# Attention values in two column tiles with a turned result, and second passes of 64 rows in pairs of heads

### What does this kernel compute?

```python
def dsa_attend(q, qi, wi, qpos, k, v, ki, kpos, topk):
    logits = jax.nn.relu(jnp.einsum('bqhd,bld->bqhl', qi, ki))
    index = jnp.einsum('bqhl,bqh->bql', logits, wi).astype(jnp.float32)
    admissible = (kpos // CHUNK)[None, :] <= (qpos // CHUNK)[:, None]
    index = jnp.where(admissible[None], index, -jnp.inf)
    top_val, sel = lax.top_k(index, topk)
    valid = jnp.isfinite(top_val)
    ...
    s = jnp.einsum('bqkgd,bqnkd->bqkgn', qg, kg).astype(jnp.float32) * (hd ** -0.5)
    s = jnp.where(valid[:, :, None, None, :], s, -jnp.inf)
    p = jax.nn.softmax(s, axis=-1).astype(v.dtype)
    o = jnp.einsum('bqkgn,bqnkd->bqkgd', p, vg)
    return o.reshape(b, nq, ATT_WIDTH)
```

### What was edited?

Heads are taken in pairs, one head from each key/value head (the columns of the queries are reordered for it). The values become the stationary operand, 64 columns wide, and the turned probs the moving one with 128 columns; the two heads of a pair write partitions 0 to 63 and 64 to 127 of one bank, in two column tiles. The result of a tile is then turned: ScalarE copies it to oT, and TensorE turns it back by transposes at the start of a later index. The second pass of the index and of the scores takes only the 64 rows of the high query part (the product of two low parts falls out); for the index of all prompt tiles, and for the scores of all but the fifth tile and the sample tile, the two heads of a pair follow one another in the two halves of the rows. pT holds 16 blocks instead of 8, kT_lo is half as large, and tiles of up to 512 keys hold four heads of probs. VectorE ends the choice of the next tile's keys before it waits for the attention's result.

```diff
-CACHED = {(NT - 2, 2): ("ci", 0), (NT - 2, 3): ("ci", 1), (NT - 1, 5): ("ck", 0)}
+CACHED = {(NT - 2, 2): ("ci", 0), (NT - 2, 3): ("ci", 1), (NT - 1, 5): ("ck", 0), (NT - 1, 7): ("ck", 1)}
...
 def held_heads(t):
 
-    return 3 if keys_of(t) <= BW + P else 2
+    return 2 if keys_of(t) > BW + P else 3 if keys_of(t) > BW else 4
+
+
+def scored_together(t):
+
+    return 1 if t == SAMPLE or held_heads(t) == 3 else 2
 
 
 def attention_order(t):
 
-    scores = lambda h: [("score", h, c) for c in range(len(chunks_of(t)))]
-    groups = range(len(groups_of(t)))
-    held = held_heads(t)
-    order, last, exps = [step for h in range(held) for step in scores(h)] + [("exp", 0, 0)], None, 1
-    if t == SAMPLE:
-        order.append(("between", "ck", 1))
+    chunks, groups, heads = range(len(chunks_of(t))), range(len(groups_of(t))), heads_of(t)
+    together = scored_together(t)
+    ahead = held_heads(t)
+    scores = lambda h: [("score", h + i, c) for c in chunks for i in range(together)]
+    order, exps = [step for h in range(0, ahead, together) for step in scores(h)] + [("exp", 0, 0)], 1
+    values = []
     if t + 2 < TILES:
         order += [("exp", 1, 0), ("between", "iq", t + 2)]
         exps = 2
-    heads = heads_of(t)
     for h in range(heads):
         for g in groups:
             order.append(("turn", h, g))
-            if last:
-                order.append(("value", *last))
-            last = (h, g)
+            if h % 2 and len(groups) > 2 and g:
+                order.append(("value", h // 2, g - 1))
         if exps < min(heads, h + 2):
             order.append(("exp", exps, 0))
             exps += 1
-        if h + held < heads:
-            order += scores(h + held)
+        if h % together == 0 and h + ahead < heads:
+            order += scores(h + ahead)
         if t + 2 < TILES and h in BETWEEN_HEADS:
             if BETWEEN_HEADS[h] == "kv":
                 order.append(("exp", exps, 0))
@@ -146,7 +149,34 @@
             order.append(("between", *CACHED[t, h]))
         if (t, h) in RETAINED:
             order += [("between", *item) for item in RETAINED[t, h]]
-    return order + [("value", *last)]
+        if h % 2 and len(groups) > 2:
+            order.append(("value", h // 2, len(groups) - 1))
+        elif h % 2 and len(groups) > 1:
+            order += [("value", h // 2, g) for g in groups]
+        elif h % 2:
+            values.append(("value", h // 2, 0))
+        elif values:
+            order.append(values.pop())
+    return order + values
...
+def reduce_order(t):
+
+    order, later = [], {}
+    held, end = held_heads(t), len(groups_of(t)) - 1
+    for step in attention_order(t):
+        if step[0] != "score":
+            order.append(step)
+        elif step[1] < held or ("turn", step[1] - held, end) in order:
+            order.append(step)
+        else:
+            later.setdefault(step[1] - held, []).append(step)
+        if step[0] == "turn" and step[2] == end:
+            order += later.pop(step[1], [])
+    firsts = [i for i, step in enumerate(order) if step[0] == "score"]
+    for i, step in zip(firsts, sorted((order[i] for i in firsts), key=lambda step: step[1:])):
+        order[i] = step
+    return order
...
+def heads_together(t):
+
+    return 1 if t == SAMPLE else 2
+
...
-    order, steps = [], [("index", h, c) for h in range(heads_of(t)) for c in range(len(chunks_of(t)))]
+    together = heads_together(t)
+    order, units = [], [[("index", h + i, c) for i in range(together)]
+                        for h in range(0, heads_of(t), together) for c in range(len(chunks_of(t)))]
     before = done = AHEAD.get(t, 0)
-    spread = -(-len(steps) * 3 // 4)
-    for i, step in enumerate(steps):
-        order.append(step)
+    spread = -(-len(units) * 3 // 4)
...
+TURNED = 16
-        kT_hi, kT_lo = (sb(f"kT_{x}", [P, KVH, NK], F32R) for x in ("hi", "lo"))
+        kT_hi = sb("kT_hi", [P, KVH, NK], F32R)
+        kT_lo = sb("kT_lo", [P, NK], F32R)
+        pT_first = sb("pT_first", [P, TURNED // 2, P])
+        place[0] += (NK - TURNED // 2 * P) * 4
...
-        pT = [sb(f"pT{i}", [P, 4, P]) for i in range(2)]
+        pT = [pT_first, sb("pT_second", [P, TURNED // 2, P])]
+        oT = pT[1][:, TURNED // 2 - 4:, :].rearrange("p j n -> p (j n)")
...
+            size = max(len(group) for group in groups_of(t))
+            turned = [step[1:] for step in attention_order(t) if step[0] == "turn"]
+            half = TURNED // 2 // size
+            for i, (h, g) in enumerate(turned):
+                before = i - 2 * half
+                slot_of[t, h, g] = pT[i // half % 2], i % half * size
+                frees[t, h, g] = (t, turned[before][0] // 2, turned[before][1]) if before >= 0 else None
+            values = [step[1:] for step in attention_order(t) if step[0] == "value"]
+            for step in values[:-1]:
+                v += 1
+                value_no[(t, *step)] = v
+
+        def turned_probs(t, h, g, j, rows=P, n=1):
+
+            buf, first = slot_of[t, h, g]
+            return buf[0:rows, first + j:first + j + n, :]
+
+        def wait_slot(eng, t, h, g):
+
+            if frees[t, h, g]:
+                eng.wait_ge(value_done, value_no[frees[t, h, g]])
+            elif t:
+                wait_filled(eng, ("back", t - 1))
 
...
         def turned_heads(t, key, a):
 
             heads = of(key)[half_rows(a), :].rearrange("p (j n) -> p j n", n=P)
-            return heads if t != SAMPLE else heads[:, :, 0:DEC]
+            if t != SAMPLE:
+                return heads
+            if key[0] == "turn_aq":
+                return heads[:, :, 0:DEC].rearrange("p (s i) n -> p s i n", i=2)
+            return heads[:, :, 0:DEC]
 
         def packed(t, dst, a, r):
 
             if t != SAMPLE:
                 return dst[r].rearrange("p (j a) n -> p j a n", a=2)[:, :, a, :]
+            if dst is aqT:
...
+                if t >= 2:
+                    turn_back(t - 2)
                 wait_drained(pe, ("turn_iq", "A", t))
...
+                    if kind != "index" or h % heads_together(t):
                         continue
                     a, b = chunks_of(t)[c]
-                    key = ("index", h, c, t)
-                    wait_free(pe, key)
-                    out = of(key)[:, 0:b - a]
-                    pe.matmul(out, iqT[:, h, :], kiT_hi[:, a:b], start=True, stop=False)
-                    pe.matmul(out, iqT[:, h, :], kiT_lo[:, a:b], start=False, stop=True).then_inc(*fills(key))
+                    both = [("index", h + i, c, t) for i in range(heads_together(t))]
+                    for i, key in enumerate(both):
+                        wait_free(pe, key)
+                        pe.matmul(of(key)[:, 0:b - a], iqT[:, h + i, :], kiT_hi[:, a:b], start=True, stop=False)
+                    for i, key in enumerate(both):
+                        r = slice(0, P) if t == SAMPLE else half_rows(i)
+                        pe.matmul(of(key)[:, 0:b - a], iqT[r, h + i, :], kiT_lo[r, a:b], start=False, stop=True)\
+                          .then_inc(*fills(key))
 
             def project_r(name, t, first=False, part=(0, PRODUCTS)):
...
+            def turn_back(t):
+
+                wait_drained(pe, ("attended", t))
+                turn_rows(("back", t), oT, heads_of(t) // 2)
+
...
             def attend(t):
                 wait_drained(pe, ("turn_aq", "A", t))
                 if t == SAMPLE:
                     wait_drained(pe, ("turn_ck", 0, 1))
+                    wait_drained(pe, ("turn_ck", 1, 1))
                 for kind, h, n in attention_order(t):
                     if kind == "between":
                         between(h, n)
                     if kind in ("between", "exp"):
                         continue
-                    kv = h // (heads_of(t) // KVH)
                     key = (kind, h, n, t)
                     if kind == "score":
+                        if h % scored_together(t):
+                            continue
                         a, b = chunks_of(t)[n]
-                        if t == SAMPLE and kv == 1:
-                            wait_drained(pe, ("turn_ck", 1, 1))
-                        wait_free(pe, key)
-                        out = of(key)[:, 0:b - a]
-                        pe.matmul(out, aqT[:, h, :], kT_hi[:, kv, a:b], start=True, stop=False)
-                        pe.matmul(out, aqT[:, h, :], kT_lo[:, kv, a:b], start=False, stop=True).then_inc(*fills(key))
+                        both = [(h + i, ("score", h + i, n, t)) for i in range(scored_together(t))]
+                        for p, key in both:
+                            wait_free(pe, key)
+                            pe.matmul(of(key)[:, 0:b - a], aqT[:, p, :], kT_hi[:, p % KVH, a:b], start=True, stop=False)
+                        for p, key in both:
+                            r = half_rows(p % KVH)
+                            pe.matmul(of(key)[:, 0:b - a], aqT[r, p, :], kT_lo[r, a:b], start=False, stop=True)\
```

(97 more changed lines are left out.)

15 lines of the change are left out of this document (6 added, 9 removed).

### What did one profiled run look like?

How to read it: one execution, slowest core, us unless ns; L and a number is a source line. 1 busy time by engine, 2 the same in 40 slices (tenths; PEclk the granted TensorE clock), 3 DMA queues, 4 the chain that set the end, 5 groups by cost and what they waited for, 6 DMA issues and landing times.

```text
span 829.7 us, 12299 instructions
## 1 busy us (share of the span) xinstructions
PE 766.2 (92%) x4167; PEld 641.8 (77%) x4167; DVE 484.5 (58%) x1188; ACT 337.0 (41%) x759; POOL 168.0 (20%) x361
## 2 busy tenths in 40 slices
PE   6899989899999898997999999999999999999993
PEld 5688868787878788877788887888788688888882
DVE  6543687979797897889756332323465533332244
ACT  6555565757575665667462111111245210101110
POOL 1332314131302113020203211222240111100111
PEclk9998999999999999999999999999999999999997
DMA  9620030303022010031446112222576632333431
GB/s 295 210 85 23 25 116 16 115 10 103 19 77 79 9 65 29 26 83 46 136 163 156 64 66 70 70 70 70 162 230 194 181 95 90 106 101 126 126 102 38
DMA packets 36863, 79.80 MB, mean 96 GB/s; under 512 B 13712, under 2 KB 14880, under 8 KB 35536
## 3 DMA queue, kind: packets, MB, share of 16 engines
q1 hardware_dynamic: 29968, 59.81, 23.1%
q0 software_dynamic: 6416, 19.31, 7.4%
q10 hardware_dynamic: 432, 0.09, 0.1%
HBM read 58.67 MB, written 20.53 MB: 95 GB/s over the span
## 4 chain that ended last, share of the span: by engine, by line
PE 56%; DVE 22%; DMA 6%; ACT 6%; issue 6%; POOL 2%; DVEq 0%; SPq 0%; ACTq 0%; POOLq 0%
PE bank L909 40%; DVE probs L1781 3%; PE bank L928 3%; DVE work L1632 3%; DMA xT<-turned_x 3%; DVE w_lo L1526 2%; PE bank L1086 2%; PE bank L941 2%; PE bank L1075 2%; DMA turned_x<-xT 1%; DMA stage<-in_w_out 1%; PE bank L1011 1%; DVE idx L1613 1%; DVE work L1667 1%; DVE top L1665 1%
## 5 line engine op out<-in xcount | busy, mean ns | idle before, releaser
L909 PE MATMUL bank<-w_hi,xT 128*128 128x512 f32 (+1 forms) x1040 | 335.9, 392 | 6.8 <-DVE xT L1559 4.0
L909 PEld LDWEIGHTS bank<-w_hi,xT 128*128 128x128 f32 x1040 | 194.6, 190 | 50.7 <-DMA xT<-turned_x 4.8
L909 PE MATMUL bank<-w_lo,xT 128*128 128x512 f32 (+1 forms) x520 | 200.5, 386 | 0.0
L909 PEld LDWEIGHTS bank<-w_lo,xT 128*128 128x128 f32 x520 | 99.0, 190 | 17.2
L1086 PE MATMUL bank<-v_sb,pT 128*128 128x64 f32 x648 | 87.9, 272 | 6.5 <-ACT pT L1334 6.3
L1086 PEld LDWEIGHTS bank<-v_sb,pT 128*128 128x128 f32 x648 | 81.8, 193 | 11.3 <-ACT pT L1334 10.6
L909 PE MATMUL bank<-w_hi,mT 128*128 128x512 f32 x256 | 82.9, 397 | 1.6 <-DVE w_lo L1526 1.6
L1334 ACT COPY pT<-bank 128x384 f32<-128x384 f32 (+3 forms) x108 | 50.7, 476 | 74.2 <-PE bank L1075 72.7
L1075 PE MATMUL bank<-ident,probs 128*128 128x128 f32 (+1 forms) x284 | 47.6, 280 | 17.9 <-ACT probs L1323 17.6
L909 PEld LDWEIGHTS bank<-w_hi,mT 128*128 128x128 f32 x256 | 48.1, 188 | 14.4 <-DVE w_lo L1526 3.2
L1323 ACT ACTIVATE probs<-probs,low 128x128 f32<-128x128 f32 (+7 forms) x60 | 47.9, 799 | 27.0 <-DVE low L1781 27.0
(11 more groups left out here) (231 smaller groups left out, 1246.1 us busy)
## 6 DMA issues: line engine op xcount, KB each, us to landing
xT<-turned_x SPq DMA_DIRECT2D x34, 512.0 KB, 4.0
stage<-in_w_in SPq DMA_DIRECT2D x40, 256.0 KB, 2.8
turned_x<-xT SPq DMA_DIRECT2D x9, 1024.0 KB, 5.2
xin<-in_x_prompt SPq DMA_DIRECT2D x16, 256.0 KB, 3.9
y_row<-in_x_prompt SPq DMA_DIRECT2D x16, 256.0 KB, 5.3
stage<-in_w_out SPq DMA_DIRECT2D x16, 256.0 KB, 3.0
out<-y_row POOLq DMA_DIRECT2D x16, 256.0 KB, 2.4
early<-in_w_in SPq DMA_DIRECT2D x3, 1024.0 KB, 6.8
```

Source lines behind the costliest of these rows:

```text
L909: mm = pe.matmul(out, (lo if which == 2 else hi)[:, k, :], (w_lo if which == 1 else w_hi)[slot][:, k, 0:width], start=(i == 0), stop=(i == ...
```

### What were the times without the change?

| what | value |
|---|---|
| time, median of 3 runs (lowest, highest) | 829.03 us (827.64, 831.55) |
| span of the profiled execution | 829.7 us |
| TensorE matmuls (PE) busy | 766.2 us, 92%, x4167 |
| TensorE weight loads (PEld) busy | 641.8 us, 77% |
| VectorE (DVE) busy | 484.5 us, 58% |
| ScalarE (ACT) busy | 337.0 us, 41% |
| GpSimd (POOL) busy | 168.0 us, 20% |
| value matmuls of 128 rows (L1086) | x648, 87.9 us busy, 272 ns each |
| copies to pT (L1334) | x108, 50.7 us busy |
| index second pass (L1012), score second pass (L1068) | x108 each |

### Faster or slower?

The kernel after took 857.2 us as the median of 4 runs (853.27 to 859.3), against 828.53 us before, the median of 4 runs on the same chip. Its profiled execution spans 851.7 us. The forecast was 821 us, with a range up to 839 us; the kernel became slower, and by more than the rival at 840 us.

A forecast was written before the change was run, and what follows sets the result against it. In the first stage, to about 430 us, TensorE and VectorE were taken as nearly full. TensorE saves 47 us, less 4 for transposes and 27 for borders, 16 net; about half arrives, 8 us: 821 us, between 805 and 839.

The forecast's parts named there:

- the rival at 840 us: Strongest case for slower: every border paid in full, TensorE loses 15 us and holds up the rest; slower had chance 0.30.
- Two value matmuls side by side at the price of one: Value matmuls: a pair in two column tiles takes 0.111 us together, so 648 fall from 67 to 36 us.
- The borders between full and smaller tiles: TensorE, some 170 stretches: each border costs up to 0.17 us if the array must empty, 58 at worst, 27 taken.
- 47 - 4 - 53: TensorE, first stage: 47 us forecast saved on values, index and scores; 4 us forecast for 34 transposes of the turned result.
- About half of TensorE's gain arrives: First stage: of TensorE's net 16 us, 8 us arrive, since VectorE's searches and score reductions keep their length.
- The choice of keys before the wait for the result, as a small help: VectorE finishes choosing keys before waiting for the attention result, which helps the next tile a little; no size given.
- the turn back as an added wait: Turning the attention result back adds a wait for ScalarE's copy; no size given for the wait.
- The way to the other side: Every border paid in full: TensorE gains 47 - 4 - 58, a 15 us loss, giving 840 us; slower had chance 0.30.

### Why was the prediction wrong?

The kernel went from 828.5 to 857.2 us, 3.3% slower by the ratio estimated from all the runs, where 821 us was forecast. The main cause is the way in which the second passes of index and scores were taken: two heads at a time, over 64 rows. That makes up 2.6 of the 3.3%, in two parts, and the new path of the values is the third:

1. The second passes over 64 rows cost 1.4%, 11 us: with them over 128 rows again, all else kept, the kernel took 844.75 us (ratio 1.019).
2. The order of pairs of heads in index and scores cost 1.2%, 10 us: undone as well, it took 837.06 us (1.007).
3. The values in two column tiles, with deferred products and a result turned back, cost 0.7%, 6 us, and brought nothing.

The kernel before took 831.1 to 831.2 us on the chips of these and the following runs, and the ratios are against that.

- **Two value matmuls side by side at the price of one: right.** The forecast took 0.111 us for a pair, from f32 matmuls of 128 columns. The trace has 0.11 us from pair to pair.
- **The borders between full and smaller tiles: mis-sized, and the sign turned on it.** The forecast allowed at most 0.17 us a border, 58 us for some 170 stretches, and said that it took half of it, because no row showed one; it wrote 27 us, but half is 29, which would have left a gain of 14 us and not 16. Measured are 0.19 us at each border of a 64-row tile and about 0.24 us for the two borders of a value stretch. The timeline has 116 stretches of 64 rows and 37 of values, four in each prompt tile and five in the sample tile; at 0.38 and 0.24 us that is 53 us, if none of it falls into idle time. A second pass of 512 columns saved 0.23 us a pair and paid 0.39; the single ones, in the fifth tile and the sample tile, saved nothing and paid as much. So TensorE's sum was 47 - 4 - 53, a loss of 10 us and not a gain; its busy time rose from 766.2 to 775.5 us. Of the 28 us that the 64-row borders cost beyond what their passes save (44 less 15.6), 11 reached the time.
- **The order of pairs: a term that the sum did not have.** The forecast treated the regrouping as free. In the kernel before, taking the index two heads at a time with unchanged full passes took 838.49 us, 1.0% more with no smaller tile in it. In the index with two chunks of keys a tile, VectorE's next addition went into the chunk it had just written, waited for the last one's semaphore, and started 0.85 us after it instead of 0.67. With the two banks of one head instead, the same bursts took 835.34 us (1.0045): the dependence is about half of that loss. What the other half is stays open: two banks at a time, or the shifted places of the other work.
- **"About half of TensorE's gain arrives": wrong for the values.** The forecast read rightly that VectorE hardly waits for scores in the attention stretches, and then paid out half of the gain all the same. With full passes and single heads, so that only the new path of the values is left, TensorE is busy 30.5 of 38 us in one attention stretch, where it was busy 33.0 of 37 before, while VectorE's busy time is 29.8 and 29.3 us: the time saved became idle time, and the clock fell once in it. That kernel reached the sample tile's index at 346.6 us, the one before at 346.1; what makes it 0.7% longer in the end was not separated. The index stretches, where TensorE was busy without a gap, are the ones that the 64-row passes made longer.
- **The clock: not foreseen.** After the change the granted clock fell to 0.5 (1.2 GHz) eight times in the first stage instead of three. At the end of one attention stretch TensorE worked 1.80 of 4 us, the clock fell, and the transposes and first matmuls of the next index ran at half speed. The mean went from 0.985 to 0.968, which is at most 15 us of full-speed time (3.2% of 852 us less 1.5% of 830). How much of the 29 us it is was not measured by itself. It lies inside the three parts, since the kernels with a part undone lost less clock as well: 0.975 with full second passes, 0.979 with single heads too. In the latter it could be the whole of the 0.7% that is left, up to 5 us. The clock can't be the whole of the 29 us: the kernel with no smaller tile kept 0.985 and was still 2.6% slower, part of that being its wider value products.
- **The choice of keys before the wait for the result, as a small help, and the turn back as an added wait: the wait came, the help was not seen.** VectorE waited as long for GpSimd's threshold as before, 12.1 us, and 2.4 us for the result turned back instead of 1.0 for the result. No run took either alone.
- **The way to the other side: its price does not follow from its terms.** For every border paid in full the forecast had TensorE lose 15 us and gave 840 us; where TensorE holds up the rest, 829 and 15 make 844. It had the right mechanism in it and no term for the order, and the measured 857.2 us lie 13 us beyond even that.

### What carries over to other kernels?

Before matmuls are packed into smaller tiles, count the borders: here each change between full and 64-row tiles cost 0.19 us, nearly a pass of 512 columns (0.23), so a packed stretch must save more than the 0.38 us of its two borders, and a smaller tile without a partner is a pure loss. A regrouping for one engine is a change for the next one: check whether it makes consecutive VectorE instructions wait for what the last one wrote. And in a stretch where another engine's chain sets the length, less work for TensorE buys idle time. The clock can fall in such idle time and stay low in the work that follows, as it did here at 299 us.

### What was unexpected of the hardware?

- A matmul in f32 with 128 stationary and 64 moving columns costs 0.103 us, one with 128 moving columns 0.111: half the columns, nearly the same price.
- Two matmuls in different column tiles start 0.01 us apart and pairs follow every 0.11 us; two of 512 columns in different halves of the rows last 0.49 us together, where one full matmul lasts 0.40.
- A border costs more than the 0.17 us by which a matmul outlasts the start of its successor: 0.19 us, in both directions, from 0.34 us between starts where 0.15 are needed.
- A VectorE addition of 512 columns that waits for the semaphore of the one just ahead, whose output it reads, starts 0.85 us after it, an independent one 0.67 us.
